# A hybrid transformer step: RWKV-7 chunks of 64 tokens, heads on partition halves, inversions and scans of several lanes side by side

### What does this kernel compute?

```
def step(s, inp):
    r_t, w_t, k_t, v_t, a_t, b_t = inp
    sa = jnp.einsum('bhvk,bhk->bhv', s, a_t)
    s = (s * w_t[:, :, None, :] + sa[..., None] * b_t[:, :, None, :]
         + v_t[..., None] * k_t[:, :, None, :])
    return s, jnp.einsum('bhvk,bhk->bhv', s, r_t)
...
xd = xin + (nbr - xin) * mu[d]
r, k, v, z = jnp.split(xd, 4, axis=-1)
w = jnp.exp(-DECAY_SCALE * jax.nn.sigmoid((w0[d] + jnp.tanh(z @ w1[d]) @ w2[d]).astype(f32)))
a = jax.nn.sigmoid((a0[d] + (z @ a1[d]) @ a2[d]).astype(f32))
y_d, s_d = wkv_scan(r_h, w.reshape(hs), k2, v_h, -kk, kk * a_h, s0, d == 1)
```

### What does the change do?

The time mixing now cuts the 384 tokens into six chunks of 64 instead of three tiles of 128. Each head's blocks are 64x64 and lie on the head's own partition half, as weights, as moving data and in the result, so that the zero-padded copies `BK` go, and all matmuls of scores, token copies, inversion and scan have 64 rows; each is written in pairs, first head and second head. There are six levels instead of seven. Two lanes go through their levels together, with `level_t1` of both, then `level_dx` of both. The scan (`scan`) takes the place of `solve`: for one direction it runs both channel halves and both streams at once (four chains for two steps, then two), in four steps of `rhs`, `sa` and `out`. The outputs `y` gather in banks 3 and 4 over both directions, which leaves three banks for everything else from `scan_start` on.

The order changes as well. All four fronts and scores now stand among the last seven units of the projection, three steps ahead of each half unit; unit 9 is projected first, and four units instead of five stand before `in_turn`. Attention and the output projection alone are the fill of levels and scans, and the scan of direction 0 is spread over the levels of lanes 2 and 3. Attention's scores also use 64 rows. The constants table shrinks by 1213 columns. The lines of the fences below are those of each kernel's own file.

```diff
-LEVELS = 7
+LEVELS = 6
+CH = 64
+NCH = T // CH
...
-        TILE_ORDER = ((0, 1, 2), (0, 2, 1))
+        PROMPT_ORDER, SAMPLE_ORDER = ((0, 1), (1, 0)), ((2, 3, 4, 5), (5, 4, 3, 2))
+        STEPS = 4
+
+        def chains(d, i):
+
+            out = [(c, c, PROMPT_ORDER[d][i]) for c in range(2)] if i < 2 else []
+            return out + [(2 + c, c, SAMPLE_ORDER[d][i]) for c in range(2)]
...
-        IN_ORDER = (6, 7, 8, 9, 10, 0, 1, 2, 3, 4, 5)
+        IN_ORDER = (9, 7, 8, 6, 10, 0, 1, 2, 3, 4, 5)
...
+            fill = [[("att_inputs", 0)], [("att_inputs", 1)], [("att_inputs", 2)]] + att + \
+                   [[("out_part", 0, j)] for j in range(6)]
...
+            fronts = []
+            for l in range(4):
+                if l == 2:
+                    fronts.append(("shift_inputs", 1))
+                fronts += [("front", l, k) for k in range(FRONT)] + [("scores", l)]
+                if l == 1:
+                    fronts.append(("short_conv",))
+            fronts.reverse()
+            slots = [(u, j) for u in IN_ORDER[4:] for j in range(2)]
+            for k, (u, j) in enumerate(slots):
+                for _ in range(3):
+                    if fronts and not (fronts[-1] == ("short_conv",) and k < 8):
+                        do(*fronts.pop())
+                do("project", u, j)
+                if j and IN_ORDER.index(u) < 8:
+                    do("mod_with", IN_ORDER.index(u))
+                if (u, j) == (IN_ORDER[7], 1):
+                    do("mod_done")
+            while fronts:
+                do(*fronts.pop())
+
+            def levels(lanes, between=lambda: None):
+                for lev in range(LEVELS):
+                    for l in lanes:
+                        do("level_t1", l, lev)
+                    between()
+                    next_fill()
+                    if lev:
+                        for l in lanes:
+                            do("level_dx", l, lev)
+                        between()
+                        next_fill()
+
+            levels((0, 1))
+            first = [("scan", 0, i, step) for i in range(STEPS) for step in SCAN]
...
+            do("scan_start")
+            levels((2, 3), scan_step)
+            while first:
+                scan_step()
+            for i in range(STEPS):
+                for step in SCAN:
+                    do("scan", 1, i, step)
+                    next_fill()
+            while fill:
                 next_fill()
...
-                        for t in range(TILES):
-                            last = nc.tensor.transpose(b[:, t * P:(t + 1) * P], src[:, t * P:(t + 1) * P], ident)
+                        for n_ in range(NCH):
+                            for h in range(2):
+                                last = mm(b[HALF[h], n_ * CH:(n_ + 1) * CH], src[HALF[h], n_ * CH:(n_ + 1) * CH],
+                                          ident[HALF[h], HALF[h]], start=True, stop=True, skip_group_check=True)
...
+                                    for h in range(2):
+                                        last = mm(b[HALF[h], col:col + 128], src[HALF[h], n_ * CH:(n_ + 1) * CH],
+                                                  AR[l][HALF[h], n_, :, :], start=True, stop=True, skip_group_check=True)
...
+                    def level_t1(l, lev):
+                        q = l % 2
+                        pe.wait_ge(sem(f"level_ready{q}"), l // 2 * LEVELS + lev + 1)
+                        if lev == 1:
+                            pe.wait_ge(sem("x_ready"), l + 1)
+                        elif lev:
+                            pr.copied(pe, f"dx_{l}_{lev - 1}")
+                        b = pr.open(pe, f"t1_{l}_{lev}")
+                        for n_ in range(NCH):
+                            for h in range(2):
+                                x = X_[q][HALF[h], n_, :] if lev else ident[HALF[h], HALF[h]]
+                                last = mm(b[HALF[h], n_ * CH:(n_ + 1) * CH], Nl[q][lev % 2][HALF[h], n_, :], x,
+                                          start=True, stop=True, skip_group_check=True)
+                        pr.close(last, f"t1_{l}_{lev}")
...
+                    def scan_start():
+                        for c in range(2):
+                            pr.open(pe, f"y{c}", 3 + c)
+                        pr.banks = [0, 1, 2]
...
-                    for l, (d, c) in enumerate(LANES):
-                        for lev in range(LEVELS):
...
-                                ins = g.tensor_tensor(Nl[lev % 2][:, 2 * t:2 * t + 2, :], G[:, t, :, 0, 0, :], m, ALU.mult)
...
+                        m = ck("level", CH, (d * LEVELS + lev) * CH)[:, None, :].to_broadcast([P, NCH, CH])
+                        g.tensor_tensor(Nl[q][lev % 2], G[l][:, :, 0, 0, :], m, ALU.mult)\
+                            .then_inc(sem(f"level_ready{q}"), 1)
```

More of the change, by code:

```diff
@@ L133, in build @@
         vT = take(T)
[L135 removed]
+        Kd = [take(512), take(512)]
         Vt = take(4 * P).rearrange("p (t d) -> p t d", t=4)
@@ L615, in solve @@
-                        pr.close(last, f"y{l}_{t}")
+                            pr.copied(pe, f"rhs{d}_{i}")
+                            b = pr.open(pe, f"sa{d}_{i}")
+                            for k, c, n_ in todo:
+                                for h in range(2):
+                                    last = mm(b[HALF[h], k * HD:(k + 1) * HD], XT[2 * d + c][HALF[h], n_, :],
+                                              rhs[d][HALF[h], k, :], start=True, stop=True, skip_group_check=True)
@@ new lines, in scan @@
+                        for k, c, n_ in sorted(todo, key=lambda x: x[1]):
+                            l = 2 * d + c
+                            for h in range(2):
+                                last = mm(bank[3 + c][HALF[h], n_ * CH:(n_ + 1) * CH], SA[d][HALF[h], k, :],
+                                          G[l][HALF[h], n_, 0, 1, :], start=False, stop=True, skip_group_check=True)
+                            if d == 1 and i == STEPS - 1:
+                                pr.close(last, f"y{c}")
@@ L840, in _ @@
+                    in_turn(lambda what, *which: level_t1(*which) if what == "level_t1" else None)
                 @block.scalar
@@ new lines, in level_t1, with scan @@
+                    def level_t1(l, lev):
+                        if lev:
+                            b = pr.filled(act, f"t1_{l}_{lev}")
+                            L.free(f(T1[l % 2], by_chunk(b[:, 0:T]), ACT.Copy), pr, f"t1_{l}_{lev}", hold=False)
+                    def scan(d, i, step):
+                        if step == "out":
+                            return
+                        ks = slice(0 if i < 2 else 2, 4)
+                        b = pr.filled(act, f"{step}{d}_{i}")
+                        L.free(f({"rhs": rhs, "sa": SA}[step][d][:, ks, :],
+                                 b[:, 0:4 * HD].rearrange("p (k v) -> p k v", k=4)[:, ks, :], ACT.Copy), pr, f"{step}{d}_{i}",
+                               hold=False)
@@ L1085, in _ @@
                     modulate_sample()
-                    for h in range(2):
-                        for x in (lora[h], BK[0][h], BK[1][h]):
-                            L.step(v.memset(x[HALF[1 - h], :], 0.0), hold=False)
-                    for k in range(5):
+                    for k in range(4):
                         for m in MOD_WITH[k]:
@@ new lines, in scan @@
+                    def scan(d, i, step):
+                        if i == 0 and step == "rhs":
+                            L.sig(tt(S0c[d][:, 2:4, :], S0[:, 2 * d:2 * d + 2, :], wide(seed_decay[:, d, :], HD), ALU.mult),
+                                  "seed_ready", hold=False)
+                        if step != "out" or i == STEPS - 1:
+                            return
+                        ks = slice(0 if i < 2 else 2, 4)
+                        b = pr.filled(dve, f"state{d}_{i}")
+                        L.free(tt(S0c[d][:, ks, :], b[:, 0:4 * HD].rearrange("p (k v) -> p k v", k=4)[:, ks, :],
+                                  wide(step_decay[:, d, decay_row(d, i), ks], HD), ALU.mult), pr, f"state{d}_{i}", hold=False)
```

605 lines of the change are left out of this document (255 added, 350 removed).

### What does the profiler show before the change?

The page is one execution under the profiler, slowest core; times in us unless marked ns, Lnnn a source line. Parts: engine busy times, 40 slices in busy tenths (PEclk is TensorE's granted clock), DMA queues, the critical chain, the costliest instruction groups (busy, mean ns, idle before and its releaser), DMA issues. The chain is left out here.

```text
span 2096.4 us, 24643 instructions
## 1 busy us (share of the span) xinstructions
PE 1862.6 (89%) x10054; PEld 1101.9 (53%) x10054; DVE 649.4 (31%) x1450; ACT 347.6 (17%) x736; POOL 166.8 (8%) x266
## 2 busy tenths in 40 slices
PE   5999788898799999999789997889978999999986
PEld 2556576775545434444345565767654544444333
DVE  2034566545312101111121436665452210111012
ACT  1022334313100000000011223342130000000001
POOL 0002031120000000000000120221100000000000
PEclk9999989998799999999989999999979999999998
DMA  8551000006299999999576410000155999999991
GB/s 331 211 210 41 31 1 1 4 27 257 104 400 391 397 428 427 428 428 427 220 287 232 150 36 16 1 1 16 41 244 226 409 382 406 427 428 428 428 427 78
DMA packets 42878, 494.03 MB, mean 236 GB/s; under 512 B 5008, under 2 KB 7056, under 8 KB 8592
## 3 DMA queue, kind: packets, MB, share of 16 engines
q1 hardware_dynamic: 40896, 490.73, 56.9%
q10 hardware_dynamic: 1872, 1.74, 0.2%
HBM read 490.35 MB, written 2.10 MB: 235 GB/s over the span
## 5 line engine op out<-in xcount | busy, mean ns | idle before, releaser
L1499 PE MATMUL bank<-arena 128*64 128x512 f32 x2048 | 462.6, 608 | 39.8 <-DMA arena<-in_exp_w 33.8
L1499 PEld LDWEIGHTS bank<-arena 128*64 128x64 f32 x2048 | 157.9, 140 | 338.4 <-issue 332.0
L470 PE MATMUL bank<-arena 128*128 128x385 f32 x704 | 236.7, 493 | 4.2 <-ACT arena L872 4.2
L1538 PE MATMUL bank<-arena 128*64 128x512 f32 x1024 | 226.8, 596 | 0.0
L834 POOL TENSOR_TENSOR arena<-arena,const 128x256 f32<-128x256 f32 x168 | 124.1, 762 | 747.0 <-DVE arena L1186 583.7
L470 PEld LDWEIGHTS bank<-arena 128*128 128x128 f32 x704 | 133.7, 193 | 93.0 <-issue 5.0
L1522 PE MATMUL bank<-arena 128*128 128x384 f32 (+2 forms) x768 | 176.9, 381 | 0.0
L1631 DVE TENSOR_TENSOR arena<-arena,bank 128x512 f32<-128x512 f32 x32 | 22.0, 688 | 467.8 <-PE bank L1499 467.8
L1538 PEld LDWEIGHTS bank<-arena 128*64 128x64 f32 x1024 | 70.7, 137 | 141.0 <-issue 139.8
L1208 DVE TENSOR_TENSOR arena<-arena,bank 128x384 f32<-128x384 f32 x176 | 95.7, 554 | 143.2 <-PE bank L560 111.9
L1522 PEld LDWEIGHTS bank<-arena 128*128 128x128 f32 x768 | 121.2, 191 | 25.6 <-issue 1.6
(11 more groups left out here) (266 smaller groups left out, 1823.6 us busy)
## 6 DMA issues: line engine op xcount, KB each, us to landing
arena<-in_exp_w SPq DMA_DIRECT2D x192, 2048.0 KB, 16.4
arena<-in_w_mod SPq DMA_DIRECT2D x48, 1024.0 KB, 5.7
arena<-in_w_in SPq DMA_DIRECT2D x22, 1024.0 KB, 8.9
arena<-in_w_out SPq DMA_DIRECT2D x8, 768.0 KB, 4.3
const<-in_const SPq DMA_DIRECT2D x1, 2245.5 KB, 11.0
arena<-in_w_out_rw SPq DMA_DIRECT2D x2, 1024.0 KB, 5.3
x_sb<-in_xT SPq DMA_DIRECT2D x1, 1536.0 KB, 6.4
out_yT<-arena SPq DMA_DIRECT2D x1, 1536.0 KB, 5.1
```

Of the source, the lines that this page charges most:

```text
L470: last = mm(b[:, 0:W - 2], w[:, c, j * P:(j + 1) * P], hT[:, c, 1:W - 1], start=(c == 0), stop=(c == KC - 1))
L1499: last = mm(b[HALF[j], :], Xg[i % 2][:, c, j, :], unit[2 * m + j][:, c * DE:(c + 1) * DE], start=(c == 0), stop=(c == KC - 1))
L1538: last = mm(b[HALF[j], :], hidT[:, f_, j, :], unit[4 + j][:, lo:lo + 512], start=(f_ == 0), stop=(f_ == FC - 1))
```

### How fast was the old version?

| | us |
|---|---|
| median of 3 runs | 2100.93 |
| lowest and highest run | 2100.87, 2104.75 |
| the profiled execution, its own time | 2098.18 |
| its span, from the first to the last instruction | 2096.4 |
| PE busy in the span | 1862.6 |
| DVE busy in the span | 649.4 |
| ACT busy in the span | 347.6 |
| POOL busy in the span | 166.8 |

### What was expected?

TensorE bounds the kernel, 87% busy. Per layer 257.7 us work plus 44 waits gives 301.7; both layers save 155.4, constants 1.5: 2098.18 becomes 1941.3, median 2.75 above, 1944 us; range 1870 to 2010 (68%).

### What happened to the run time?

Faster: a run takes 6.4% less time than it did.

The changed kernel takes 1965.43 us (median of four runs, 1957.31 to 1973.61) where the kernel before takes 2100.90 on the same chip: ratio 0.9358, 95% interval 0.9342 to 0.9375. That is 135.5 us less; 157 were forecast, and 1965 lies inside the range. The profiled execution took 1965.14 us, its span is 1963.1. The direction and the mechanism were right, and 21 us are to be accounted for.

A forecast was written before the change was run, and what follows sets the result against it.

The forecast's parts named there:

- Price of a record, 28 ns: TensorE matmul record of 64 rows and 64 columns in levels, token copies and scans: 28 ns, bounds 16 and 112.
- the sum of 74.0 us less: TensorE work per layer on levels, solves or scans, token copies, scores and 384-column records: from 162.6 to 88.6 us.
- Rivals 1 and 2: Pairs don't overlap, 56 ns a record (2100 us, 11%); or weights not loaded ahead, 112 ns (2436 us, 6%).
- Waits, 44 us: TensorE's waits per layer up to the head means, summed over all stages: 44 us, where they were 48.
- rival 3: The new order waits more, in fronts, three banks and softmax: 94 us of waits per layer, 2044 us, 8%.
- First `Z`: TensorE's wait ahead of the first low-rank matmul, for VectorE's `diff` and four shifts: 5.1 us.
- second 7.68 for 10.6: TensorE's wait ahead of the second low-rank matmul, for sums, short convolution (7.2) and four shifts: 10.6 us.
- the fronts: TensorE's waits in the four lanes' fronts, behind head sums and VectorE products: 2.7, 4.5, 0, 0, and 1 us.
- the levels of lanes 0 and 1: TensorE's waits while two lanes alternate: 4 us, only rotary work ahead of VectorE's first adds showing; under 5 counts as right.
- lanes 2 and 3 with the first scan: TensorE's waits in these levels: 6 us, from three banks instead of five and adds behind softmax work on VectorE.
- The mask on GpSimd, costed at nothing: Level masks on GpSimd: 1.1 us each for 384 columns, one level ahead, so no wait was added.
- rival 4: Levels and scans run at the lower clock, 1.2 GHz, with half the array used: 72 us more per layer, 2088 us, 7%.

The follow-up runs named there:

- `mask_dve`: Changed kernel with all 24 level masks per layer on VectorE instead of GpSimd, each a level ahead: 1961.79 us (0.9339).
- Experiment 3: Changed kernel with extra matmuls ahead of both waits for `Z`: ten and twenty 1962.24 us, then six and ten 1954.07 us.
- the last two kernels: Changed kernel with fronts and second scan reordered, half unit ahead of first `Z`: 1914.12 us; the same with masks of levels 2 to 5 on VectorE: 1899.84 us.
- the first filling of the waits: Changed kernel with ten extra matmuls of 384 columns ahead of the first wait for `Z` and twenty ahead of the second: 1962.24 us (0.9344).

### Why was the prediction off by 21 us?

By its steps, per layer unless said otherwise:

- **Price of a record, 28 ns, and the sum of 74.0 us less:** right; 28 to 29 ns, 74.6 less at full clock in either layer. Changes of shape and tails are inside that. Rivals 1 and 2 didn't happen: the two heads write one bank, in its two partition halves, and 24 records still take 0.70 us, where one half by itself costs 58 ns a record. The Trainium skill says in TensorEngine Tiling, Restrictions and Gotchas, that different row tiles can't access one bank at the same time; for these pairs the trace doesn't agree, and the measurement decides.
- **Waits, 44 us:** 45.9, and 46.6 in the second layer, so that rival 3 with its 94 didn't happen either. First `Z` 4.67 for 5.1; second 7.68 for 10.6 (the convolution took 5.7 us, 187.55 to 193.26, for 7.2, and the four shifts some 1.3 for 2.9); ScalarE's 1.1 twice, as forecast; the fronts 9.8 for 8.2; the levels of lanes 0 and 1, where under 5 was called right, 7.5 (1.10, 1.02, 1.89 and 3.49) for 4; lanes 2 and 3 with the first scan 5.2 for 6; the second scan 8.2 for 8. That the sum came out so near is in part luck: 2.9 us less at the second `Z` and 3.5 more in the levels cancel.
- **The mask on GpSimd, costed at nothing:** this step failed. "One level ahead" names a cover on TensorE's side, and the cost is on VectorE's: the products of lane 3 (2 us of the 4.18) and, at 284, two softmax steps of four columns that took 0.95 and 0.92 us ahead of the `T1` copies, part of the 3.49 (without GpSimd's masks, in `mask_dve`, these two wait 2.1 and 1.6 us less). The Trainium skill says this in SBUF — State Buffer, Who interferes with whom: a VectorE instruction with two SBUF inputs contends with a GpSimd instruction that reads SBUF, and the one that comes second waits. The trace agrees for L1192 to L1194 and L1208.
- **The clock, left out of the sum:** this is the missing term, 7.8 us in the first layer and 9.1 in the second, 17 of the 21. The forecast had the clock as rival 4, in levels and scans, from a half-used array. From the first level to the output projection (255.20 to 387.13) the granted clock is 0.94, so rival 4 didn't happen. The clock fell for the most part in the fronts (31 of the 47.8 us), above all behind waits that the forecast itself listed as 5.1 and 10.6 us. With waits between 4 and 8 us it should have asked what the work behind them costs; the earlier trace rows showed 0.69 behind a wait of 5.02. Experiment 3 shows it for these two waits. The Trainium skill (TensorE: Matmul & The Clock Gate, HAM oscillation) tells of work that starts at the lower clock behind such waits; the trace agrees with its 7.83 and 6.29 us at 0.50.
- **The rest:** the two stretches together are 20.2 us over the forecast of 603.4: the clock 16.9, the waits 4.5, the work at full clock 1.2 less. What stands ahead of the stretch, the constants' load with it, brought 0.83 of the 1.5 (99.66 us for 100.49); layer tails and experts, which the change does not touch, are longer by 1.05 us between the stretches and by 1.72 behind them. Within 0.3 us that makes the 23.8 of the profiled execution, 1965.14 for 1941.3; the medians differ by 21 because the forecast put the median 2.75 us above the profiled execution, and it is 0.3.

In the changed kernel the time follows the clock from run to run as well: 1957.31 us at a mean granted clock of 0.945, 1965.14 at 0.942, 1965.71 at 0.941, 1973.61 at 0.936.

What stays open: short parts at half clock also stand behind waits of under 2 us (1.89 ahead of the one at 277), while a wait of 1.93 at 373 has none behind it; which of the short waits make the clock fall is not settled. Nor is why the softmax turn waits longer in the last two kernels.

### What carries over to other kernels?

A wait that is new on TensorE is costed twice: its length, and the work behind it at half clock, here 3 to 4 us behind waits of 5 and 8. Work that is "one step ahead" on GpSimd isn't hidden by that alone: here it held up VectorE's rows beside it; look for VectorE rows of two lengths. After a rebuild like this the order is the next thing to read: what stands between two dependent steps, on each engine, was worth another 66 us here, with four of the six masks moved to VectorE.

### Not expected of the hardware

- Two records of 64 rows and 64 columns, one in each row half, start 4 ns apart (255.199 and 255.203 us) and write the same bank: 24 in alternating order take 0.70 us, 29 ns a record; of one half alone a record costs 58.
- An instruction on three or four columns took 0.92 to 0.96 us on VectorE beside a mask on GpSimd, 0.16 to 0.17 without.
- A matmul of 384 columns in fp32 is two records of 326 ns each (twenty are 40 records in 13.07 us); the first filling of the waits missed that. That the 32-bit operands are the reason is not shown: every matmul here has them, and a transpose of them is one record.
